# One exponential per score pair, kept in SBUF, in the attention stage of a float32 encoder

## The chip, the cores and the metric

The kernel runs on one core of a Trainium2 chip. The metric is the device time of one execution in microseconds (us), the median over runs. A core has five engines that run their own instruction streams side by side: TensorE (PE; its weight loads are listed as PEld), VectorE (DVE), ScalarE (ACT), GpSimd (POOL) and the queue of SyncE (SP) that issues the transfers. They meet through semaphores alone, written out by hand here. SBUF and PSUM are the two on-chip memories; PSUM has eight banks, and TensorE writes its products there.

## What is computed

Two request groups, 2048 and 512 tokens of width 1024, go through a trunk of two layers with the same weights. The first layer holds the attention that the change touches: 12 heads, queries and keys 96 wide, values 64 wide, no mask.

```python
def one_block(qblk):
    s = jnp.einsum('bqhd,bkhd->bhqk', qblk, k, preferred_element_type=jnp.float32) * scale
    p = jax.nn.softmax(s, axis=-1)
    return jnp.einsum('bhqk,bkhd->bqhd', p.astype(v.dtype), v)
```

Beside it each layer has a small attention over 256 memory rows, a SiLU gate and an output projection; the second layer mixes tokens in chunks of 128 in place of the attention. All is float32. To keep float32's accuracy on TensorE, an operand x is split into a high half, x rounded to the type fp32r, and a low half, x minus the high one, and products of halves are summed.

## The kernel before, in words

The program is a chain of stages with a barrier between them: latents (norms and the down projections), heads (queries, keys and values), attention, and then for each layer the gate with the memory attention and the output projection, with the token mixer between the layers. Only `attention` (line 932) is touched.

In attention the work is cut into chunks: 12 heads times 5 blocks of 512 queries, 60 in all. Four of the five blocks of a head are of the long request and run over 2048 keys, the fifth is of the short one and runs over 512. A unit is one pair of key tiles (256 keys) against the 512 queries of the chunk. A long chunk has 8 units and a short one 2, which makes 48 x 8 + 12 x 2 = 408 units. Scores are held keys by queries, as a tile of 128 partitions by 2 x 512 columns: two PSUM banks. There are two such pairs of banks, `sc0` and `sc1`, used in turn.

What each engine does for a unit:

- TensorE: `scores` (lines 1086 to 1102), six matmuls of 512 columns into `sc`, with a 97th row that subtracts the query's maximum; `maximum` (1104), up to two matmuls for the maxima of a later chunk, 22 pieces ahead; `value` (1115), four matmuls, two with the high half `ph` of the exponentials (128 rows of v: high and low) and two with the low half `pl`, whose v has a row of ones. In step t the order is scores of unit t+1, maximum, value of unit t-2. Scores of a unit wait on `p_lo`, the low half of the unit before the last, since that one was the last to read the same banks.
- ScalarE: `exps` (1175) waits for the scores, for a free slot of `ph` (ring of four: the values of unit t-4 done, and the sum over it done), and takes the exponential of the scores twice: once rounded into `ph` (line 1180), once in float32 in place, back into the score banks (line 1181). Once a chunk `upper` and `total_hi` copy results of the chunk before.
- VectorE: `low_of` (1284) waits for the second exponential and writes `pl` = banks minus `ph` (line 1288); then `maxima` (1271) reduces two banks of the maxima, 512 columns each. Once a chunk it forms the negated maxima `neg` (line 1282) and a sum `half` (1293).
- GpSimd: adds `ph` of the chunk's units into `acc` (line 1254), one add of 128 x 1024 for each unit but the first, all in SBUF. Once a chunk: `fold` (1224), `total_lo` (1230) and `join` (1238), of 512 columns each.
- SyncE's queue: loads of keys, values and queries, and stores of the results.

The order is written out in the `step` functions of the engines; no planner is involved.

Of the kernel before, what the change touches and what calls it, by code (L numbers as in the profile page):

```python
# [6 lines left out]
ALU = mybir.AluOpType  # L7
ACT = mybir.ActivationFunctionType
# [4 lines left out]
P = 128  # L13
# [15 lines left out]
BLK = 512  # L29


def f32(ap):

    return ap.bitcast(F32)
# [40 lines left out]
def after(eng, sem, value):  # L75

    if not isinstance(value, int) or value > 0:
        eng.wait_ge(sem, value)
# [826 lines left out]
def before(c, by):  # L905

    return Chunk(c.n - by)
# [9 lines left out]
def run_chunks(eng, step):  # L917

    for n in range(Chunk.COUNT):
        step(Chunk(n))  # L920


def max_pieces(c, t):


    at = 2 * (c.g0 + t) + Chunk.LEAD
    head, rest = at // Chunk.PIECES, at % Chunk.PIECES
    ahead = Chunk(head * Chunk.PARTS + min(rest // 16, Chunk.PARTS - 1))
    return ahead, [at - ahead.mx0, at - ahead.mx0 + 1] if ahead.exists() else []


def attention(nc, K, qT, kT, vS, omix, sums_out):

    SCALE = float(QK) ** -0.5
# [3 lines left out]
    with Space(nc, "at") as s:  # L938
        kt = s.sb("kt", [QK + 1, 2, 2, TOK], F32R)
        qt = s.sb("qt", [QK + 1, 4, 2, BLK], F32R)  # L940
        v = s.sb("v", [P, 2, TILES, VR + 1], F32R)
        pick = s.sb("pick", [P, 98], F32R)
        ph = s.sb("ph", [P, 4, 2, BLK], F32R)
        pl = s.sb("pl", [P, 4, 2, BLK], F32R)
        acc = s.sb("acc", [P, 2, 2 * BLK])
# [10 lines left out]
        sc = [s.ps(f"sc{u}", [P, 2, BLK]) for u in range(2)]  # L956
# [26 lines left out]
        def keys_loaded(c):  # L983

            return 16 * sum(len(list(key_pieces(n))) for n in range(c.head % 2, c.head + 1, 2))

        def stored(c):

            return c.half * 48 - (16 if c.slot == 0 else 0)

        def has_before(c):

            return c.n > 0

        def free_of_sum(c, t):

            if c.g0 + t < 4:
                return 0
            u, at = unit(c.g0 + t - 4)
            return u.sum0 + max(at, 1)  # L1000

        with nc.Block() as block:
# [83 lines left out]
            def _(pe):  # L1086
                def scores(c, t):
                    if t == 0:
                        pe.wait_ge(row_in[c.slot], c.half * 64 + 64)
                        if c.part == 0:  # L1090
                            pe.wait_ge(kl_load[c.kv], keys_loaded(c))
                    g = (c.g0 + t) % 2
                    after(pe, p_lo, c.g0 + (t - 1))
                    for b in range(2):
                        ks = slice((c.tile0 + 2 * t + b) * P, (c.tile0 + 2 * t + b + 1) * P)
                        pe.matmul(sc[g][:, b, :], kt[:, c.kv, 0, ks], qt[:, c.quad, 0, :], start=True,  # L1096
                                  stop=False)
                        pe.matmul(sc[g][:, b, :], kt[0:QK, c.kv, 0, ks], qt[0:QK, c.quad, 1, :], start=False,  # L1098
                                  stop=False)
                        m = pe.matmul(sc[g][:, b, :], kt[0:QK, c.kv, 1, ks], qt[0:QK, c.quad, 0, :],  # L1100
                                      start=False, stop=True)
                    m.then_inc(scored, 1)
# [38 lines left out]
                maximum(c0, range(c0.pieces))  # L1141
                maximum(c0.ahead(1), range(Chunk.LEAD - 16))
                scores(c0, 0)

                def finish_values(c):
# [27 lines left out]
            @block.scalar  # L1173
            def _(act):
                def exps(c, t):
                    g = (c.g0 + t) % 4
                    act.wait_ge(scored, c.g0 + (t + 1))
                    after(act, valued, c.g0 + (t - 3))
                    after(act, summed, free_of_sum(c, t))
                    act.activation(ph[:, g], sc[g % 2][:], ACT.Exp, scale=SCALE).then_inc(p_hi, 1)  # L1180
                    act.activation(sc[g % 2][:], sc[g % 2][:], ACT.Exp, scale=SCALE).then_inc(p_in, 1)  # L1181

                def take_low(n, slot, waits):
                    act.copy(low[:, slot, :], o_lo[0:ROW_HI + 1, :]).then_inc(low_in, 1)

                def upper(c):
                    act.wait_ge(valued, c.g0 + c.pairs)
                    after(act, half_in, c.n)
                    act.copy(up[:], o_hi[VH:2 * VH, :]).then_inc(up_in, 1)
                    if c.n >= 2:  # L1190
                        act.wait_ge(o_out[c.slot], stored(c))
                        act.wait_ge(o_in, c.n - 1)
                    act.copy(low[:, c.slot, :], o_lo[0:ROW_HI + 1, :]).then_inc(low_in, 1)

                def total_hi(c):
                    act.wait_ge(folded, c.n + 1)
                    after(act, tot_mm, c.n - 1)
                    act.copy(tot_hi[:, c.slot, :], tot[:, c.slot, :]).then_inc(tot_hi_in, 1)

                def step(c):  # L1200
                    prev = before(c, 1)
                    for t in range(c.pairs):
                        exps(c, t)
                        if has_before(c) and t == 1:
                            upper(prev)
                        if has_before(c) and t == (2 if c.pairs == 8 else 1):
                            total_hi(prev)

                run_chunks(act, step)
                last = Chunk(Chunk.COUNT - 1)  # L1210
                upper(last)
                total_hi(last)
                act.wait_ge(tot_mm, last.n + 1)
                act.wait_ge(o_out[1 - last.slot], stored(last) + (16 if last.slot == 0 else 0)
                            - (16 if last.slot == 1 else 0) + (48 if last.slot == 1 else 0))
                act.copy(low[ROW_HI:ROW_HI + 1, 1 - last.slot, :], o_lo[ROW_HI:ROW_HI + 1, :]
                         ).then_inc(low_in, 1)
# [51 lines left out]
            @block.vector  # L1269
            def _(dve):  # L1270
                def maxima(c, pieces):
                    for n in pieces:
                        dve.wait_ge(mx_mm, c.mx0 + (n + 1))
                        dve.tensor_reduce(mx[:, n:n + 1], mxp[n % 2][:], AX.X, ALU.max).then_inc(mx_in, 1)  # L1274
                    if len(pieces) and pieces[-1] == c.pieces - 1:
                        dve.wait_ge(mx_in, c.mx0 + c.pieces)
                        dve.tensor_reduce(m4[:], mx[:, 0:c.pieces].rearrange("p (q n) -> p q n", q=4),
                                          AX.X, ALU.max).then_inc(m4_in, 1)
                        dve.wait_ge(m4_in, c.n + 1)
                        if c.n >= 2:  # L1280
                            dve.wait_ge(row_in[c.slot], c.half * 64)
                        dve.tensor_scalar(neg[:, c.slot, :], m4[:], -1.0, None, ALU.mult).then_inc(neg_in, 1)

                def low_of(c, t):
                    g = (c.g0 + t) % 4
                    dve.wait_ge(p_in, c.g0 + (t + 1))
                    after(dve, valued, c.g0 + (t - 3))
                    dve.tensor_tensor(pl[:, g], sc[g % 2][:], f32(ph[:, g]), ALU.subtract).then_inc(p_lo, 1)  # L1288

                def halves(c):  # L1290
                    dve.wait_ge(up_in, c.n + 1)
                    after(dve, o_in, c.n)
                    dve.tensor_tensor(half[:], o_hi[0:VH, :], up[:], ALU.add).then_inc(half_in, 1)  # L1293

                dve.memset(f32(kt[QK:QK + 1, :, 0, :]), 1.0).then_inc(const_in, 1)
                dve.memset(f32(v[:, :, :, 2 * VH:2 * VH + 1]), 1.0).then_inc(const_in, 1)
                dve.memset(f32(v[:, :, :, 2 * VH + 1:VR + 1]), 0.0).then_inc(const_in, 1)
                dve.memset(f32(pick[:, 0:ROW_HI]), 0.0).then_inc(const_in, 1)
                dve.memset(f32(pick[:, ROW_HI:ROW_HI + 1]), 1.0).then_inc(const_in, 1)
                maxima(Chunk(0), range(16))  # L1300
                maxima(Chunk(1), range(Chunk.LEAD - 16))

                def step(c):
                    for t in range(c.pairs):
                        low_of(c, t)
                        if has_before(c) and t == 1:
                            halves(before(c, 1))
                        maxima(*max_pieces(c, t))

                run_chunks(dve, step)  # L1310
                halves(Chunk(Chunk.COUNT - 1))
# [941 lines left out]
```

## Time and profile before

| | |
|---|---|
| median of 3 runs | 3508.45 us (3508.15 to 3511.12) |
| the profiled execution's own time | 3507.9 us |
| its span in the profile | 3505.9 us |
| TensorE busy | 3293.0 us, 94% |
| VectorE busy | 2003.7 us, 57% |
| ScalarE busy | 1685.7 us, 48% |
| GpSimd busy | 1391.6 us, 40% |
| granted TensorE clock, mean | 0.968 |

The shares are means over all stages. GpSimd is busy at 80 to 90% in the slices of the page that hold the attention (roughly 525 to 1725 us of the span) and nearly idle after them. "Idle before" in a row is the time that the engine stood still just ahead of these instructions, and the name behind the arrow is what it was waiting for. A matmul's busy time is modelled and overlaps the next one's, so the pace of TensorE is read from start to start.

### The profile page before, as it was taken

Reading aid. Unit: us, or ns where it says so; the run is one execution under the profiler, and the core shown is the slowest. Engines: PE = TensorE matmul, PEld = TensorE weight load, DVE = VectorE, ACT = ScalarE, POOL = GpSimd, SP = SyncE. Lnnn points to the kernel's source line nnn. Section 1 sums busy time; section 2 is a strip of 40 time slices with the busy share of each in tenths; the row PEclk is TensorE's granted clock in tenths of the full one; section 3 lists DMA queues with packets and bytes.
Section 4 is the critical chain, followed back from the end, with each engine's and each line's share of the span. In section 5 each row is a group of like instructions: output and inputs, shape, how many; then the busy total and the mean of one; then the engine's idle time right before and its main releaser. Section 6 shows DMA issues by size and latency. Waiting matters only on the chain. (4 is left out here: it accounts for less than half of the span.)

```text
span 3505.9 us, 47874 instructions
## 1 busy us (share of the span) xinstructions
PE 3293.0 (94%) x17708; PEld 2785.0 (79%) x17708; DVE 2003.7 (57%) x2897; ACT 1685.7 (48%) x2412; POOL 1391.6 (40%) x914
## 2 busy tenths in 40 slices
PE   8969969999999999999799996996999979999899
PEld 8968847777777777777589996885888869999787
DVE  4447768888888888888543333443333343333432
ACT  4446637777777777777644443102222234444200
POOL 1148748888888888888600000000000010000000
PEclk9979979999999999999999998998999979999999
DMA  7768882323232122321233225884222253222565
GB/s 282 258 238 312 309 245 49 66 64 67 64 67 49 45 62 63 68 62 26 108 133 107 85 88 164 223 231 181 89 91 96 101 194 130 91 87 83 154 194 160
DMA packets 380211, 454.50 MB, mean 130 GB/s; under 512 B 51704, under 2 KB 317304, under 8 KB 367728
## 3 DMA queue, kind: packets, MB, share of 16 engines
q1 hardware_dynamic: 380016, 451.91, 41.8%
q8 instruction: 122, 2.00, 0.2%
q14 instruction: 73, 0.60, 0.1%
HBM read 262.07 MB, written 189.64 MB: 129 GB/s over the span
## 5 line engine op out<-in xcount | busy, mean ns | idle before, releaser
L1254 POOL TENSOR_TENSOR at_acc<-at_acc,at_ph 128x1024 f32<-128x1024 f32 x288 | 690.8, 2398 | 76.8 <-ACT at_ph L1180 55.9
L1180 ACT ACTIVATE at_ph<-at_sc 128x1024 fp32r<-128x1024 f32 x408 | 418.6, 1026 | 321.6 <-PE at_sc L1100 321.2
L1288 DVE TENSOR_TENSOR at_pl<-at_sc,at_ph 128x1024 fp32r<-128x1024 f32 x408 | 498.5, 1222 | 129.6 <-ACT at_sc L1181 129.4
L1274 DVE TENSOR_REDUCE at_mx<-at_mxp 128x1 f32<-128x512 f32 x816 | 522.1, 681 | 24.8 <-PE at_mxp L1111 24.0
L1181 ACT ACTIVATE at_sc<-at_sc 128x1024 f32<-128x1024 f32 x408 | 415.6, 1019 | 0.0
L171 PE MATMUL gm_gate<-gm_h,gm_g_hi 128*128 128x256 f32 x1280 | 366.9, 287 | 0.0
L172 PE MATMUL gm_gate<-gm_h,gm_g_hi 128*128 128x256 f32 x1280 | 362.1, 283 | 0.0
L173 PE MATMUL gm_gate<-gm_h,gm_g_lo 128*128 128x256 f32 x1280 | 361.9, 283 | 0.0
L1096 PE MATMUL at_sc<-at_qt,at_kt 97*128 97x512 f32 x816 | 330.5, 405 | 4.1 <-DVE at_pl L1288 2.1
L1098 PE MATMUL at_sc<-at_qt,at_kt 96*128 96x512 f32 x816 | 324.8, 398 | 0.0
L1125 PE MATMUL at_o_hi<-at_ph,at_v 128*128 128x512 f32 x816 | 322.5, 395 | 2.1 <-DVE at_half L1293 2.1
L1100 PE MATMUL at_sc<-at_qt,at_kt 96*128 96x512 f32 x816 | 322.6, 395 | 0.0
L1127 PE MATMUL at_o_lo<-at_pl,at_v 128*97 128x512 f32 x816 | 321.7, 394 | 0.0
L1595 POOL TENSOR_TENSOR gm_rstd<-gm_mean,all_mhalf 128x4 f32<-128x4 f32 x40 | 40.3, 1007 | 645.3 <-DVE gm_mean L1740 645.3
L1111 PE MATMUL at_mxp<-at_kt,at_qt 96*128 96x512 f32 x816 | 275.6, 410 | 21.5 <-DMA at_kt<-kT 16.8
L171 PE MATMUL ou_acc<-ou_o_hi,ou_og 128*128 128x512 f32 x640 | 252.7, 395 | 41.7 <-DVE ou_o_lo L160 33.4
L172 PE MATMUL ou_acc<-ou_o_lo,ou_og 128*128 128x512 f32 x640 | 251.6, 393 | 0.0
L173 PE MATMUL ou_acc<-ou_o_hi,ou_og 128*128 128x512 f32 x640 | 251.3, 393 | 0.0
L172 PEld LDWEIGHTS gm_gate<-gm_h,gm_g_hi 128*128 128x128 f32 x1280 | 245.5, 192 | 0.9
L171 PEld LDWEIGHTS gm_gate<-gm_h,gm_g_hi 128*128 128x128 f32 x1280 | 245.4, 192 | 0.9
L173 PEld LDWEIGHTS gm_gate<-gm_h,gm_g_lo 128*128 128x128 f32 x1280 | 245.3, 192 | 0.0
L1875 ACT CAST ou_og<-ou_full 128x1024 fp32r<-128x1024 f32 x40 | 42.0, 1049 | 387.6 <-DVE ou_full L1892 387.6
(245 smaller groups left out, 7363.7 us busy)
## 6 DMA issues: line engine op xcount, KB each, us to landing
gm_h<-hT SPq DMA_DIRECT2D x48, 1024.0 KB, 6.9
hT<-lat_n_h SPq DMA_DIRECT2D x24, 1024.0 KB, 6.1
hT<-sg_n_h SPq DMA_DIRECT2D x24, 1024.0 KB, 3.8
qT<-hd_stq SPq DMA_DIRECT2D x60, 384.0 KB, 5.1
kT<-hd_stk SPq DMA_DIRECT2D x60, 384.0 KB, 4.5
at_qt<-qT SPq DMA_DIRECT2D x120, 192.0 KB, 3.0
sgT<-gm_sg SPq DMA_DIRECT2D x80, 256.0 KB, 2.1
ou_o<-omix SPq DMA_DIRECT2D x40, 512.0 KB, 6.4
```

The source lines that it names most:

```text
L171: pe.matmul(out, a_hi, w_hi, start=first, stop=False)
L172: pe.matmul(out, a_hi, w_lo, start=False, stop=False)
L173: return pe.matmul(out, a_lo, w_hi, start=False, stop=last)
L1096: pe.matmul(sc[g][:, b, :], kt[:, c.kv, 0, ks], qt[:, c.quad, 0, :], start=True, stop=False)
L1098: pe.matmul(sc[g][:, b, :], kt[0:QK, c.kv, 0, ks], qt[0:QK, c.quad, 1, :], start=False, stop=False)
L1100: m = pe.matmul(sc[g][:, b, :], kt[0:QK, c.kv, 1, ks], qt[0:QK, c.quad, 0, :], start=False, stop=True)
L1125: pe.matmul(o_hi[:], v[:, c.kv, n, 0:2 * VH], ph[:, g, b, :], start=first and b == 0, stop=last and b == 1)
L1180: act.activation(ph[:, g], sc[g % 2][:], ACT.Exp, scale=SCALE).then_inc(p_hi, 1)
L1181: act.activation(sc[g % 2][:], sc[g % 2][:], ACT.Exp, scale=SCALE).then_inc(p_in, 1)
L1254: pool.tensor_tensor(acc[:, c.slot, :], f32(ph[:, (g - 1) % 4]).rearrange("p b n -> p (b n)") if t == 1 else acc[:, c.slot, :], now, ALU.a ...
L1274: dve.tensor_reduce(mx[:, n:n + 1], mxp[n % 2][:], AX.X, ALU.max).then_inc(mx_in, 1)
L1288: dve.tensor_tensor(pl[:, g], sc[g % 2][:], f32(ph[:, g]), ALU.subtract).then_inc(p_lo, 1)
```

## The change

The exponential is taken once, into a new SBUF tile `p` with a ring of three, and signals `p_in`. ScalarE then waits for its own exponential, and for a free slot of `ph`, and copies `p` into `ph` with rounding. VectorE waits for `p_hi` in place of `p_in`, and subtracts `ph` from `p`; both of its inputs are now in SBUF. TensorE's scores wait for `p_in` in place of `p_lo`. The exponential has a new wait, that the low half of unit t-3 was taken, for the slot of `p`.

```diff
@@ -940,6 +940,7 @@
         qt = s.sb("qt", [QK + 1, 4, 2, BLK], F32R)
         v = s.sb("v", [P, 2, TILES, VR + 1], F32R)
         pick = s.sb("pick", [P, 98], F32R)
+        p = s.sb("p", [P, 3, 2, BLK])
         ph = s.sb("ph", [P, 4, 2, BLK], F32R)
         pl = s.sb("pl", [P, 4, 2, BLK], F32R)
         acc = s.sb("acc", [P, 2, 2 * BLK])
@@ -1090,7 +1091,7 @@
                         if c.part == 0:
                             pe.wait_ge(kl_load[c.kv], keys_loaded(c))
                     g = (c.g0 + t) % 2
-                    after(pe, p_lo, c.g0 + (t - 1))
+                    after(pe, p_in, c.g0 + (t - 1))
                     for b in range(2):
                         ks = slice((c.tile0 + 2 * t + b) * P, (c.tile0 + 2 * t + b + 1) * P)
                         pe.matmul(sc[g][:, b, :], kt[:, c.kv, 0, ks], qt[:, c.quad, 0, :], start=True,
@@ -1174,11 +1175,14 @@
             def _(act):
                 def exps(c, t):
                     g = (c.g0 + t) % 4
+                    u = (c.g0 + t) % 3
                     act.wait_ge(scored, c.g0 + (t + 1))
+                    after(act, p_lo, c.g0 + (t - 2))
+                    act.activation(p[:, u], sc[g % 2][:], ACT.Exp, scale=SCALE).then_inc(p_in, 1)
+                    act.wait_ge(p_in, c.g0 + (t + 1))
                     after(act, valued, c.g0 + (t - 3))
                     after(act, summed, free_of_sum(c, t))
-                    act.activation(ph[:, g], sc[g % 2][:], ACT.Exp, scale=SCALE).then_inc(p_hi, 1)
-                    act.activation(sc[g % 2][:], sc[g % 2][:], ACT.Exp, scale=SCALE).then_inc(p_in, 1)
+                    act.copy(ph[:, g], p[:, u]).then_inc(p_hi, 1)
@@ -1283,9 +1287,9 @@
                 def low_of(c, t):
                     g = (c.g0 + t) % 4
-                    dve.wait_ge(p_in, c.g0 + (t + 1))
+                    dve.wait_ge(p_hi, c.g0 + (t + 1))
                     after(dve, valued, c.g0 + (t - 3))
-                    dve.tensor_tensor(pl[:, g], sc[g % 2][:], f32(ph[:, g]), ALU.subtract).then_inc(p_lo, 1)
+                    dve.tensor_tensor(pl[:, g], p[:, (c.g0 + t) % 3], f32(ph[:, g]), ALU.subtract).then_inc(p_lo, 1)
```

## Rows read from the trace of the kernel before

**Rows 1.** Busy time of the attention stretch: PE, PEld, DVE, ACT, POOL, clock, DMA share, GB/s

```profile
524.00:1717.00 1193.00, 1184.73 (x4974) 906.87 (x4973) 1044.57 (x1379) 884.75 (x991) 1051.52 (x524) 1.00 0.26 56
```

**Rows 2.** Timeline of a steady long chunk: start us, us, engine, line, [idle before]

```profile
1504.67 10.04 POOL L1254 TENSOR_TENSOR at_acc<-at_acc,at_ph 128x1024 f32<-128x1024 f32 x4
...
1505.76 0.40 PE L1096 MATMUL at_sc<-at_qt,at_kt 97*128 97x512 f32 x1
...
1507.35 1.03 ACT L1180 ACTIVATE at_ph<-at_sc 128x1024 fp32r<-128x1024 f32 x1 [0.85 <-PE at_sc L1100]
...
1508.54 0.40 PE L1096 MATMUL at_sc<-at_qt,at_kt 97*128 97x512 f32 x1
...
1509.33 1.23 DVE L1288 TENSOR_TENSOR at_pl<-at_sc,at_ph 128x1024 fp32r<-128x1024 f32 x1 [0.37 <-ACT at_sc L1181]
```

**Rows 3.** Waits in the attention stretch: total us, times, longest us

```profile
POOL at_acc L1254 <- ACT at_ph L1180: 154.1, 100, 45.2
...
PEld at_sc L1096 <- DVE at_pl L1288: 28.0, 53, 1.1
```

**Rows 4.** Lines' instructions in attention: duration ns min/median/max, first and last start us

```profile
L1254 POOL TENSOR_TENSOR at_acc<-at_acc,at_ph x288: 2372/2398/2422, 528.0 to 1710.7; 128x1024 f32<-128x1024 f32 x144
L1254 POOL TENSOR_TENSOR at_acc<-at_ph x60: 2349/2400/2408, 525.2 to 1714.5; 128x1024 f32<-128x1024 f32 x60
...
L1238 POOL TENSOR_TENSOR at_ost<-at_half,at_low x60: 1266/1287/1307, 558.1 to 1724.0; 64x512 f32<-64x512 f32 x60
...
L1288 DVE TENSOR_TENSOR at_pl<-at_sc,at_ph x408: 1207/1225/1226, 523.9 to 1714.5; 128x1024 fp32r<-128x1024 f32 x136
```

**Rows 5.** The same, of forms like the new ones in later stages

```profile
L1773 DVE TENSOR_TENSOR gm_p_lo<-gm_p,gm_p_hi x40: 1224/1225/1226, 1788.3 to 3256.0; 128x1024 fp32r<-128x1024 f32 x40
...
L1875 ACT CAST ou_og<-ou_full x40: 1044/1049/1055, 2147.9 to 3481.3; 128x1024 fp32r<-128x1024 f32 x40
```

**Rows 6.** Timeline of GpSimd at the seam of two chunks

```profile
1021.17 1.29 POOL L1230 TENSOR_TENSOR at_tot_lo<-at_tot,at_tot_hi 128x512 fp32r<-128x512 f32 x1 [0.61 <-ACT at_tot_hi L1198]
1022.42 1.29 POOL L1238 TENSOR_TENSOR at_ost<-at_half,at_low 64x512 f32<-64x512 f32 x1
1023.67 1.29 POOL L1224 TENSOR_TENSOR at_tot<-at_acc 128x512 f32<-128x512 f32 x1
```

**Rows 7.** Timeline of the start of the heads stage, VectorE and GpSimd

```profile
229.17 1.54 POOL L733 TENSOR_TENSOR hd_cosq<-hd_cosq,hd_graw 128x640 f32<-128x640 f32 x1
...
230.24 1.68 DVE L160 TENSOR_TENSOR hd_uq_lo<-all_w_raw,hd_uq_hi 128x1152 fp32r<-128x1152 f32 x1 [9.33 <-ACT hd_uq_hi L155]
...
230.66 2.66 POOL L734 TENSOR_TENSOR hd_sinq<-hd_sinq,hd_graw 128x640 f32<-128x640 f32 x1
...
231.84 1.49 DVE L793 TENSOR_TENSOR hd_gcol<-hd_graw_qk 96x1 f32<-96x1 f32 x1
```

**Rows 8.** Lines L817 and L1282, as in rows 4

```profile
L817 DVE TENSOR_TENSOR hd_mean<-hd_mean,hd_kpms x20: 170/172/554, 246.7 to 475.1; 128x12 f32<-128x12 f32 x20
...
L1282 DVE TENSOR_SCALAR at_neg<-at_m x60: 170/756/1679, 514.8 to 1688.2; 128x4 fp32r<-128x4 f32 x60
```

**Rows 9.** Timeline of the longest run of line L817

```profile
354.49 0.60 POOL L761 TENSOR_TENSOR hd_m<-hd_qn,hd_sinq 128x192 f32<-128x192 f32 x1
...
354.57 0.55 DVE L817 TENSOR_TENSOR hd_mean<-hd_mean,hd_kpms 128x12 f32<-128x12 f32 x1 [0.27 <-DVE hd_mean L814]
```

**Rows 10.** Timeline of a run of line L1282 in attention, beside GpSimd's add

```profile
735.59 2.38 POOL L1254 TENSOR_TENSOR at_acc<-at_acc,at_ph 128x1024 f32<-128x1024 f32 x1
...
737.25 0.75 DVE L1282 TENSOR_SCALAR at_neg<-at_m 128x4 fp32r<-128x4 f32 x1
```

**Rows 11.** A stretch of the heads stage, columns as in rows 1

```profile
350.00:370.00 20.00, 18.75 (x108) 16.36 (x107) 14.77 (x21) 12.06 (x19) 15.63 (x13) 1.00 0.85 301
```

**Rows 12.** Timeline of matmuls at the lower clock, first unit of attention

```profile
519.59 0.63 PE L1098 MATMUL at_sc<-at_qt,at_kt 96*128 96x512 f32 x1
...
520.01 0.63 PE L1100 MATMUL at_sc<-at_qt,at_kt 96*128 96x512 f32 x1
```

## The prediction, made before the changed kernel was run

> **What bounds the kernel now.** I read the page's shares first, then the attention stretch by windows. The reader is to see there that TensorE is busy for 1184.7 of 1193 us, at a granted clock of 1.00, with GpSimd at 1051.5, VectorE at 1044.6 and ScalarE at 884.8 [rows 1]. So TensorE sets the pace, but GpSimd and VectorE are 88% full beside it, with no slack to speak of. The timeline shows the unit: the first score matmul of one unit starts at 1505.76, that of the next at 1508.54, so 2.78 us for twelve matmuls, 0.23 us each [rows 2]. In the waits, scores held up by the low half cost 28.0 us in 53 places [rows 3]; this is the wait that the change shortens. GpSimd's wait for `ph`, 154.1 us in 100 places, is its spare time.
>
> **The part that helps.** The score banks come free after one exponential of 1.03 us [rows 2], no longer after two and a subtraction of 1.22 us. That can give back at most the 28.0 us, and at least nothing, since other waits can move up. ScalarE trades a 1.02 us exponential for a copy from SBUF; the nearest row is a rounding copy of the same size at 1.049 us [rows 5]. It also waits for its own exponential, which no row shows on ScalarE; between nothing and some 0.3 us. I take 0.2, because GpSimd's adds, which wait for each other in the same way, start 2.54 us apart ((10.04 - 2.40) / 3) and take 2.40 [rows 2, 4], a gap of 0.14, and a start-to-start overlap of about 0.1 between ScalarE's two passes is lost too. That makes about 2.3 us a unit, under TensorE's 2.78, so I cost it at nothing; without that cover it would be 0.25 us a unit. The new wait of the exponential for the low half of unit t-3 is old by then. Behind it on ScalarE stand the copies of `upper`, 0.6 us of work a chunk each, which VectorE and GpSimd await; they come no later while the pace is set elsewhere. No transfer is added, and SP's queue keeps its order.
>
> **The part that costs.** VectorE's subtraction reads PSUM and SBUF now, and takes 1207 to 1226 ns, all 408 times, though GpSimd adds beside it nearly always [rows 4]. After the change it reads two SBUF tiles. Taken alone that costs nothing: the same subtraction from SBUF takes 1225 ns in a later stage, where GpSimd is idle [rows 5]. The question is what it costs beside GpSimd's adds, which read and write SBUF too. Three places show it.
>
> First, the start of the heads stage [rows 7]. VectorE's subtraction of two SBUF tiles starts at 230.24, in the middle of a GpSimd operation that ends at 230.71, and ends at 231.92, which is 1.21 us after that end. The next GpSimd operation starts at 230.66, and takes 2.66 us where its twin took 1.54: it ends at 233.32, 1.40 after the subtraction. The tiny VectorE operation behind it, one element for each partition, takes 1.49 us and ends at 233.33, with GpSimd's. Each waited for the other to finish.
>
> Second, a tiny VectorE operation with two SBUF inputs, usually 172 ns, took 554 when GpSimd had started 0.08 us before it, and ended at 355.12, where GpSimd's ended at 355.09 [rows 8, 9].
>
> Third, in attention itself: the negation of the maxima, SBUF to SBUF, takes 170 ns at the least and 756 at the median [rows 8]; the run at 737.25 ends at 738.00, GpSimd's add at 737.97 [rows 10]. So VectorE does get its turn between two adds.
>
> On such conflicts the Trainium skill says (SBUF — State Buffer, "Who interferes with whom") that a VectorE instruction with two SBUF inputs contends with a GpSimd one that reads SBUF, that one with a single SBUF input does not, and that the second to start waits for the whole of the first. By that rule, with whole durations, each subtraction would put its 1.22 us on GpSimd's time; the heads rows above give less, as part of an operation's start hides behind the other.
>
> **The sum.** In turn with a subtraction, GpSimd's time is what counts. From rows 7: the subtraction holds GpSimd for 1.21 us at 1152 columns, so 1.08 at 1024, and the GpSimd operation after it needs 0.14 us less than alone (1.40 against 1.54). A pair is 1.08 + (2.40 - 0.14) = 3.34 us, against 2.54 for an add without one: 0.80 more. That is over TensorE's 2.78.
>
> GpSimd's chain without subtractions: small operations start 1.25 us apart [rows 6]. A long chunk has 7 x 2.54 + 3 x 1.25 = 21.5 us, a short one 2.54 + 3.75 = 6.3. 48 x 21.53 + 12 x 6.29 = 1109 us. The 408 subtractions add 0.80 each: 326. At the seams, VectorE's reductions (1.29 us for the two of a unit) can miss the turn after a small operation, and GpSimd waits for ScalarE there; between nothing and one small operation a chunk, 60 x 1.29 = 77 us; I take 30, nearer to nothing because GpSimd has up to three units in hand. Together 1465 us. Today the same stretch, from the first add at 525.2 to the last join at 1725.3, is 1200 us [rows 4]. So +265 us, on the profiled execution's 3507.9: **3773 us**. Its own time lies 0.55 under the median of the runs, which is nothing beside this.
>
> Bounds: handovers at 0.80 without anything at the seams give 1435, +235, 3743. The full 1.225 us each and 77 at the seams give 1109 + 500 + 77 = 1686, +486, 3994. I stay near the lower end, since rows 7 show this very alternation, and the upper end has no row of its own.
>
> TensorE follows: 2.78 of each 3.4 us. Its clock I keep at 1.00, as in a stretch of the heads stage where 108 matmuls started in 20 us, or 0.19 us apart, with waits between them, and the clock was 1.00 [rows 11]. The 28.0 us of the removed wait are gone either way, and nothing is gained by it: late next is `ph`, whose slot waits for the add.
>
> **Rivals.**
> - *No contention at this size*: the forecast's faster side. The subtraction keeps its 1.22 us and GpSimd its 2.54; TensorE still bounds, and the score waits vanish. At most 28 us less, likeliest some 15 as the reductions' waits stay: 3493. It decides if the two operations interleave. For it: adds are 1024 columns long where rows 9 show tiny ones. Against: rows 7, where both sides were long and both waited. Chance 0.05.
> - *One-sided*: VectorE waits for the add's end, GpSimd is not held. VectorE gets ten turns in a long chunk for eight subtractions, and misses some beside the small operations; half an add a chunk, 60 x 1.3 = 78 us: 3586. Against: GpSimd's 2.66 for 1.54 in rows 7, a single row. Chance 0.07.
> - *Dear handovers*: near the full 1.225 us each, with turns missed at the seams, 3850 to 3994, say 3900. For it: the skewed chain of waits, scores, exponential, copy, subtraction, is closed by rings of three and four. Chance 0.19.
> - *The clock drops* because TensorE now waits in each unit. At the lower level of 1.2 GHz matmuls start 0.42 us apart [rows 12], twelve of them 5.0 us, which exceeds the pair's 3.34: 408 x 5.04 = 2056, +856 us, 4364. Rows 11 speak against it. Chance 0.02.
> - *The change does not do what it says*: the copy or the wait for it costs more than bounded, so that ScalarE sets the pace. It would have to reach 3.4 us a unit from 2.3. Chance below 0.02.
>
> **How the numbers follow.** The alternation as summed, 3743 to 3850, has 0.65; its likeliest value is the prediction. The range, 3700 to 3950, takes in the lower dear handovers, and a little under the bound, for subtractions that fall into GpSimd's own waits; it leaves out the free case, the one-sided one and the clock, some 0.16, and the top of the dear one. A measurement of this kernel can tell about 0.2%, or 7 us, from no change. Faster: the free case, 0.05. Within 0.2%: 0.02, if gain and waits cancel. Slower: the rest, 0.93.
>
> **What would show it.** The subtraction's line, 1225 ns now, at a median of 1.8 us or more, its longest runs near 3.3, and ending about 0.03 us after an add, or 1.08 after. GpSimd's adds at 3 to 3.5 us and not 2.40, and GpSimd above 95% busy in attention, mostly in its waits for the port. A unit on TensorE of 3.4 us, waits of the scores for the exponential or of the values for the low half in place of the old ones, clock 1.00. ScalarE's two passes 1.02 and 1.05 us, idle longer than today. Stages before and after the same. The prediction is wrong if the subtraction stays at 1.22 us, if GpSimd's adds stay at 2.40 while it waits, or if TensorE's clock falls.

## The result, and the profile after

The changed kernel takes 3828.09 us (3826.13 to 3829.81), against 3509.78 for the kernel before in the same series: a ratio of 1.0908, with a 95% interval of 1.0893 to 1.0923. That is 318 us more, where 265 were forecast. The profiled execution took 3829.2 us, with a span of 3827.4.

The attention stretch by windows, columns as in [rows 1]:

```profile
528.00:2046.00 1518.00, 1327.35 (x4976) 976.84 (x4974) 1388.29 (x1377) 936.78 (x990) 1396.24 (x526) 0.92 0.21 44
```

It has grown from about 1195 to 1520 us; no other stage changed. GpSimd is busy for 92% of it, VectorE for 91%, TensorE no longer bounds, and its granted clock is 0.92 where it was 1.00. GpSimd's groups in the stretch, with busy us, mean ns, and idle before:

```profile
L1258 POOL TENSOR_TENSOR at_acc<-at_acc,at_ph 128x1024 f32<-128x1024 f32 x288 | 851.1, 2955 | 39.7 <-ACT at_ph L1185 18.1 <-POOL at_acc L1258 0.9
L1258 POOL TENSOR_TENSOR at_acc<-at_ph 128x1024 f32<-128x1024 f32 x60 | 194.3, 3238 | 125.4 <-ACT at_ph L1185 125.4
L1242 POOL TENSOR_TENSOR at_ost<-at_half,at_low 64x512 f32<-64x512 f32 x60 | 133.1, 2218 | 0.0
L1234 POOL TENSOR_TENSOR at_tot_lo<-at_tot,at_tot_hi 128x512 fp32r<-128x512 f32 x60 | 122.5, 2042 | 2.3 <-ACT at_tot_hi L1202 2.3
L1228 POOL TENSOR_TENSOR at_tot<-at_acc 128x512 f32<-128x512 f32 x60 | 107.3, 1788 | 3.8
```

The work is the same as before, yet each group is longer: 1408.3 us in sum, against 1066.6 by the same groups of the page and stretch of before, 341.7 more, or 0.84 us for each of 408 subtractions. The single lines say how (ns min/median/max, as in [rows 4]):

```profile
L1258 POOL TENSOR_TENSOR at_acc<-at_acc,at_ph x288: 2353/3166/3453, 532.2 to 2033.3; 128x1024 f32<-128x1024 f32 x144
L1258 POOL TENSOR_TENSOR at_acc<-at_ph x60: 2371/3444/3497, 528.6 to 2038.6; 128x1024 f32<-128x1024 f32 x60
...
L1242 POOL TENSOR_TENSOR at_ost<-at_half,at_low x60: 1262/2267/2292, 567.4 to 2049.2; 64x512 f32<-64x512 f32 x60
...
L1292 DVE TENSOR_TENSOR at_pl<-at_p,at_ph x408: 1205/1814/4714, 526.0 to 2037.5; 128x1024 fp32r<-128x1024 f32 x136
```

An add takes 2.35 us when nobody is ahead of it, as before, and 3.4 when it waits for a subtraction, 1.05 more. A subtraction takes 1.21 us, or what is left of GpSimd's operation and 1.08 more. The timeline of a seam shows the turns:

```profile
1506.94 3.44 POOL L1258 TENSOR_TENSOR at_acc<-at_acc,at_ph 128x1024 f32<-128x1024 f32 x1 [0.28 <-ACT at_ph L1185]
...
1509.42 2.04 DVE L1292 TENSOR_TENSOR at_pl<-at_p,at_ph 128x1024 fp32r<-128x1024 f32 x1
1510.34 2.25 POOL L1234 TENSOR_TENSOR at_tot_lo<-at_tot,at_tot_hi 128x512 fp32r<-128x512 f32 x1
...
1512.55 2.38 POOL L1258 TENSOR_TENSOR at_acc<-at_acc,at_ph 128x1024 f32<-128x1024 f32 x1
1512.59 3.43 DVE L1292 TENSOR_TENSOR at_pl<-at_p,at_ph 128x1024 fp32r<-128x1024 f32 x1
...
1514.90 2.26 POOL L1242 TENSOR_TENSOR at_ost<-at_half,at_low 64x512 f32<-64x512 f32 x1
```

The add ends at 1510.38 and the subtraction at 1511.46, 1.08 later. The low half of the total, 1.29 us alone, ends at 1512.59, 1.13 after that. The next subtraction, asked for 0.04 us after an add had begun, ends at 1516.02: again 1.09 after the add's end at 1514.93. And the join ends at 1517.16, 1.14 later. Reductions, which read PSUM, run in between at their old length.

The waits of the stretch, in us in total, times, and the longest (the 48.0 is the wait before the very first add):

```profile
POOL at_acc L1258 <- ACT at_ph L1185: 143.5, 81, 48.0
PEld at_mxp L1112 <- DVE at_mx L1278: 143.2, 208, 3.7
PE at_mxp L1112 <- DVE at_mx L1278: 110.2, 72, 3.2
...
PEld at_o_lo L1136 <- POOL at_tot_lo L1234: 87.1, 47, 2.6
```

The scores, which waited 28.0 us for the low half [rows 3], no longer do. TensorE waits for VectorE's reductions, which stand behind held-up subtractions, and for GpSimd's low half of the total.

### The profile page after: what moved, and what is told of

It is laid out like the page before. It is cut to its first block and busy times, and to the rows that moved or that the text cites. A ratio compares the mean times of both kernels' runs of the same rounds, so it can differ in the third digit from the quotient of the medians.

```text
span 3827.4 us, 48279 instructions
## 1 busy us (share of the span) xinstructions
PE 3432.3 (90%) x17708; PEld 2853.6 (75%) x17708; DVE 2350.0 (61%) x2897; ACT 1739.8 (45%) x2412; POOL 1733.6 (45%) x914
## 5 line engine op out<-in xcount | busy, mean ns | idle before, releaser
L1292 DVE TENSOR_TENSOR at_pl<-at_p,at_ph 128x1024 fp32r<-128x1024 f32 x408 | 812.7, 1993 | 108.1 <-ACT at_ph L1185 104.3
L1258 POOL TENSOR_TENSOR at_acc<-at_acc,at_ph 128x1024 f32<-128x1024 f32 x288 | 851.1, 2955 | 39.7 <-ACT at_ph L1185 18.1
L1181 ACT ACTIVATE at_p<-at_sc 128x1024 f32<-128x1024 f32 x408 | 418.1, 1025 | 581.7 <-PE at_sc L1101 561.3
L1112 PE MATMUL at_mxp<-at_kt,at_qt 96*128 96x512 f32 x816 | 311.9, 448 | 136.6 <-DVE at_mx L1278 112.4
L1185 ACT CAST at_ph<-at_p 128x1024 fp32r<-128x1024 f32 x408 | 428.3, 1050 | 13.0
L1112 PEld LDWEIGHTS at_mxp<-at_kt,at_qt 96*128 96x128 f32 x816 | 164.9, 202 | 253.1 <-DVE at_mx L1278 152.9
L1126 PE MATMUL at_o_hi<-at_ph,at_v 128*128 128x512 f32 x816 | 345.2, 423 | 8.7 <-DVE at_half L1297 5.0
L1099 PE MATMUL at_sc<-at_qt,at_kt 96*128 96x512 f32 x816 | 347.0, 425 | 0.0
L1101 PE MATMUL at_sc<-at_qt,at_kt 96*128 96x512 f32 x816 | 345.7, 424 | 0.0
L1128 PE MATMUL at_o_lo<-at_pl,at_v 128*97 128x512 f32 x816 | 342.4, 420 | 0.0
L1258 POOL TENSOR_TENSOR at_acc<-at_ph 128x1024 f32<-128x1024 f32 x60 | 194.3, 3238 | 125.4 <-ACT at_ph L1185 125.4
```

The costliest lines, as they stand in the source:

```text
L1112: pe.matmul(mxp[n % 2][:], qt[0:QK, c.quad, 0, qn * P:(qn + 1) * P], kt[0:QK, c.kv, 0, kb * BLK:(kb + 1) * BLK], start=True, stop=True).th ...
L1181: act.activation(p[:, u], sc[g % 2][:], ACT.Exp, scale=SCALE).then_inc(p_in, 1)
L1185: act.copy(ph[:, g], p[:, u]).then_inc(p_hi, 1)
L1258: pool.tensor_tensor(acc[:, c.slot, :], f32(ph[:, (g - 1) % 4]).rearrange("p b n -> p (b n)") if t == 1 else acc[:, c.slot, :], now, ALU.a ...
L1292: dve.tensor_tensor(pl[:, g], p[:, (c.g0 + t) % 3], f32(ph[:, g]), ALU.subtract).then_inc(p_lo, 1)
```

## The experiments

**Are GpSimd's adds the cause?** The first two runs cut the adds to 32 columns, in the changed kernel and in the one before; `acc` starts as ones, and the sum over keys is left out for the other columns.

```diff
-                            pool.tensor_tensor(acc[:, c.slot, :], ...
+                            few = slice(0, 32)
+                            pool.tensor_tensor(acc[:, c.slot, few], ...
```

> The changed kernel with GpSimd's adds cut from 1024 columns to 32, so the sum over keys is left out but for 32 columns (the other columns hold a constant). Fold, the low half of the total and the join stay at 512 columns. Theory A (turns at the memory port between VectorE's two-input subtraction and GpSimd's adds make the whole loss): the subtraction's median falls from 1.81 us to 1.22 to 1.25, the stretch of attention goes to TensorE's own pace, some 1170 to 1200 us, and the time is 3480 to 3515 us. Rival B (the loss is in the new chain: a copy that waits for its own exponential, the ring of three, or the subtraction from SBUF itself): the time stays above 3650 us and the scores or values still wait.

> The kernel before with the same cut of GpSimd's adds to 32 columns. It gives the floor that the first run is to be held against. Theory A: nothing changes against the kernel before, 3500 to 3512 us, since GpSimd held nobody up; the difference to the first run is then what the earlier release of the score banks is worth by itself, 0 to 28 us in favour of the first run. Rival B: the first run is slower than this one by over 100 us.

Measured: 3504.6 us for the changed kernel with small adds (ratio to the kernel before 0.9994, 0.9984 to 1.0003), and 3506.4 for the kernel before with them (0.9996, 0.9987 to 1.0006). The whole loss is gone with the adds' length. The two agree within their uncertainty, so the earlier release of the score banks, with all else that the change does, is worth about nothing. The small add is a good probe of the turns. First the changed kernel with it, then the page of the kernel before with it:

```profile
L1259 POOL TENSOR_TENSOR at_acc<-at_acc,at_ph x288: 253/1292/1295, 530.8 to 1708.8; 128x32 f32<-128x32 f32 x144
...
L1293 DVE TENSOR_TENSOR at_pl<-at_p,at_ph x408: 1211/1226/1670, 525.8 to 1713.4; 128x1024 fp32r<-128x1024 f32 x136
```

```profile
L1289 DVE TENSOR_TENSOR at_pl<-at_sc,at_ph 128x1024 fp32r<-128x1024 f32 x408 | 499.1, 1223 | 129.3 <-ACT at_sc L1181 127.4
```

An add of 0.25 us takes 1.29 at the median, since `ph` releases it and the subtraction at the same moment, and it loses. It shows as busy time, not as idle. It costs nothing here: GpSimd has room.

**Which accesses collide?** Each add replaced by a memset of a wider `acc`, 2560 columns, which only writes; the sum over keys is left out.

```diff
-                            pool.tensor_tensor(acc[:, c.slot, :], ...
+                            pool.memset(acc[:, c.slot, :], 1.0).then_inc(summed, 1)
```

> The changed kernel with each of GpSimd's adds replaced by a memset of 2560 columns, which only writes SBUF; by the memsets of 2048 columns of the page before (1.80 us) it takes about 2.25 us, near the add's 2.40. The sum over keys is left out. Theory A1 (only GpSimd's reads collide with the second input of VectorE): the memsets keep their length and the subtraction is at 1.22 us beside them, the three small operations a chunk still wait, time 3490 to 3540 us. Theory A2 (any GpSimd access to SBUF collides): the memsets are drawn out by 0.8 us each, and the time is about 3740 to 3790 us.

Measured: 3602.0 us, ratio 1.0275 (1.0252 to 1.0298). The time lies in neither range; the rows decide for A1. The lines of the memset and of the negation, and the memset's group with its idle time:

```profile
L1258 POOL MEMSET at_acc<- x348: 2229/2237/2265, 528.2 to 1810.8; 128x2560 f32 x174
...
L1283 DVE TENSOR_SCALAR at_neg<-at_m x60: 170/2037/2073, 516.2 to 1780.9; 128x4 fp32r<-128x4 f32 x60
```

```profile
L1258 POOL MEMSET at_acc<- 128x2560 f32 x348 | 778.7, 2238 | 324.4 <-ACT at_ph L1185 312.4
```

A stretch of its timeline, GpSimd and VectorE:

```profile
1199.07 1.29 POOL L1242 TENSOR_TENSOR at_ost<-at_half,at_low 64x512 f32<-64x512 f32 x1
1199.14 2.30 DVE L1289 TENSOR_TENSOR at_pl<-at_p,at_ph 128x1024 fp32r<-128x1024 f32 x1
...
1200.29 6.96 POOL L1258 MEMSET at_acc<- 128x2560 f32 x3
...
1202.88 2.04 DVE L1283 TENSOR_SCALAR at_neg<-at_m 128x4 fp32r<-128x4 f32 x1
1202.95 1.96 DVE L1289 TENSOR_TENSOR at_pl<-at_p,at_ph 128x1024 fp32r<-128x1024 f32 x1
...
1204.10 1.28 DVE L1275 TENSOR_REDUCE at_mx<-at_mxp 128x1 f32<-128x512 f32 x2
...
1205.30 1.22 DVE L1289 TENSOR_TENSOR at_pl<-at_p,at_ph 128x1024 fp32r<-128x1024 f32 x1
```

No memset is drawn out, 2265 ns at most, and the subtraction at 1205.30 takes its 1.22 us beside one. The subtraction at 1199.14 waits for the join, which reads SBUF: it ends at 1201.44, 1.08 after it. The negation, 0.17 us of work, is different: its record lasts 2.04 us beside the memsets. But the subtraction behind it starts 0.07 us after it, and the reduction behind that 1.15 us later, as after a subtraction that nothing holds up. So VectorE went on, and only the ends of the two, at 1204.92 and 1204.91, came late. Beside adds it does stand still: in the kernel before, the instruction behind a negation starts 0.67 us after it at the median, and beside the memsets 0.08.

The Trainium skill says (SBUF — State Buffer, "Who interferes with whom") that a VectorE instruction with two SBUF inputs contends with a GpSimd one that reads SBUF, not with one that only writes it, and that one in a two-port mode contends with GpSimd and then blocks fully. The subtractions agree with the first half. The prediction told that rule without the exception for two-port modes. Whether the negation, which has one SBUF input, runs in such a mode no row says; that it is held up at all would fit, that VectorE goes on behind it beside a memset does not, and here the measurement decides.

What is left, 94 us, comes with GpSimd idle for over 300 us of the stretch. Two waits of TensorE's weight loads in this run, and then the one of the run with small adds to hold them against:

```profile
PEld at_mxp L1112 <- DVE at_mx L1275: 85.1, 231, 0.7
PEld at_sc L1097 <- DMA at_qt<-at_neg: 32.9, 35, 2.9
```

```profile
PEld at_mxp L1112 <- DVE at_mx L1279: 42.4, 140, 0.4
```

The late end of the negation holds back the transfer of its result, and the scores of the next chunk wait for that, 32.9 us in 35 places; in the changed kernel it is 0.5. The maxima come later too. I return to this below.

**Release of the banks, in the full kernel.**

```diff
-                    after(pe, p_in, c.g0 + (t - 1))
+                    after(pe, p_lo, c.g0 + (t - 1))
```

> The changed kernel with TensorE's scores waiting for the low half again, as before the change, so that only the move to SBUF is left. Theory A (GpSimd's turns bound): the earlier release of the banks is worth little once GpSimd bounds, so 3828 to 3860 us. Rival C (the release of the banks carries part of the load, because the subtraction now ends late): over 3900 us, with the scores waiting for the low half for over 100 us in total.

Measured: 3818.6 us, 1.0880 (1.0857 to 1.0903), just under the range of theory A and, within the intervals, the same as the changed kernel. The waits of TensorE's weight loads:

```profile
PEld at_sc L1097 <- DVE at_pl L1292: 194.5, 158, 3.8
...
PEld at_mxp L1112 <- DVE at_mx L1278: 59.4, 86, 2.0
```

The scores do wait for the low half again, as rival C had it, and the wait for the maxima is 59.4 us in place of 143.2. But the time is far from C's 3900 us, and rival C falls: it matters little at which of the two waits TensorE stands.

**The wait at the total.** TensorE's `total(prev)` moved from step 3 to step 5.

```diff
-                        if t == 3 and has_before(c):
+                        if t == 5 and has_before(c):
```

> The changed kernel with TensorE's two matmuls of the total of the chunk before moved from step 3 to step 5 of a long chunk. In the changed kernel TensorE stands there for GpSimd's low half of the total, 87.1 and 68.7 us in total on its two queues, and GpSimd stands for 97 us in all, mostly at the second unit of a chunk. Theory S (that stand is what starves GpSimd at the seams): the stand falls below 20 us, GpSimd's gaps to 30 to 60 us, and the time to 3760 to 3800 us. Rival R (the starving comes from VectorE's reductions, late behind its subtractions): only the place of the wait moves, and the time stays at 3815 to 3835 us.

Measured: 3841.3 us, 1.0954 (1.0936 to 1.0972). TensorE's waits for the low half of the total fall from 87.1 us to 7.5, and those for the maxima rise from 143.2 to 221.3. Theory S falls, R holds in kind, at slightly more than it gave.

**Half the dose.** Even units as before the change, odd units as after it.

```diff
+                    if g % 2:
+                        u = g // 2
...
+                        act.activation(p[:, u], sc[1][:], ACT.Exp, scale=SCALE).then_inc(p_in, 1)
+                        act.wait_ge(p_in, c.g0 + (t + 1))
...
+                        act.copy(ph[:, g], p[:, u]).then_inc(p_hi, 1)
+                        return
```

> Half the dose: odd units in the form of the changed kernel (one exponential into SBUF, then a rounding copy, the subtraction from SBUF), even units in the form before (two exponentials, the subtraction from PSUM). 204 of 408 subtractions can meet GpSimd. GpSimd alone, gaps within its chain included, needs some 1081 us; at 0.84 us a meeting that makes 1252 us, over TensorE's 1198. Theory A (the loss begins where GpSimd's chain outgrows TensorE's, plus up to 97 us at the seams): attention 1252 to 1350 us, 3560 to 3660 us, nearer to 3600. Rival L (the loss is proportional to the number of subtractions from SBUF): half of 318, 3668 us.

Measured: 3637.8 us, 1.0377 (1.0359 to 1.0394): +130, 41% of the loss at half of the subtractions, inside the range of theory A, toward its upper end. In one trace the two forms stand side by side:

```profile
L1298 DVE TENSOR_TENSOR at_pl<-at_sc,at_ph x204: 1202/1224/1227, 523.3 to 1835.1; 128x1024 fp32r<-128x1024 f32 x102
L1298 DVE TENSOR_TENSOR at_pl<-at_p,at_ph x204: 1209/1226/4347, 526.0 to 1837.6; 128x1024 fp32r<-128x1024 f32 x102
```

The form that reads PSUM never takes over 1227 ns; the one that reads SBUF twice takes up to 4347.

**One exponential without SBUF.**

```diff
-                    act.activation(ph[:, g], sc[g % 2][:], ACT.Exp, scale=SCALE).then_inc(p_hi, 1)
                     act.activation(sc[g % 2][:], sc[g % 2][:], ACT.Exp, scale=SCALE).then_inc(p_in, 1)
+                    act.wait_ge(p_in, c.g0 + (t + 1))
+                    act.copy(ph[:, g], sc[g % 2][:]).then_inc(p_hi, 1)
...
-                    dve.wait_ge(p_in, c.g0 + (t + 1))
+                    dve.wait_ge(p_hi, c.g0 + (t + 1))
```

> One exponential alone, without SBUF: ScalarE takes it in place in the score banks, waits for itself, copies it rounded into ph, and VectorE subtracts from the banks as before; scores wait for the low half as before. All other parts are the kernel before. Theory A: neither the single exponential nor ScalarE's wait for itself costs anything that TensorE sees; the unit's chain grows by 0.1 to 0.15 us, which may add 0 to 15 us at the score waits, so 3505 to 3523 us, and the subtraction stays at 1.22 us. Rival B: over 3600 us.

Measured: 3546.5 us, 1.0108 (1.0091 to 1.0125): 38 us more, over the range of A and far under that of B. A pair of ScalarE's passes in the kernel before, a pair in this run, and this run's wait for the low half:

```profile
1205.10 1.03 ACT L1180 ACTIVATE at_ph<-at_sc 128x1024 fp32r<-128x1024 f32 x1 [1.33 <-PE at_sc L1100]
1206.02 1.02 ACT L1181 ACTIVATE at_sc<-at_sc 128x1024 f32<-128x1024 f32 x1
```

```profile
1203.55 1.01 ACT L1180 ACTIVATE at_sc<-at_sc 128x1024 f32<-128x1024 f32 x1 [0.73 <-PE at_sc L1100]
1204.59 1.01 ACT L1182 CAST at_ph<-at_sc 128x1024 fp32r<-128x1024 f32 x1
```

```profile
PEld at_sc L1096 <- DVE at_pl L1289: 65.5, 91, 1.3
```

ScalarE's second pass starts 1.04 us after its first where it started 0.92 after, for the wait for itself. The chain from scores to free banks is 0.12 us longer, the waits for the low half go from 28.0 us [rows 3] to 65.5, and the time by 38. So the single exponential does cost something while the banks are held. I take it that the early release pays this back in the first run, and that the agreement of the first two is made of both; no run has the small adds with the banks held, so that is not shown by itself.

**Can the aim be had without SBUF?** The seam work of the kernel before moved one or two steps back (`total_hi` and `total_lo` after step 3, `total` at step 5).

> The kernel before with only the seam work moved: ScalarE's and GpSimd's halves of the total after step 3 in place of 2, TensorE's total at step 5 in place of 3, for long chunks. It asks whether the 28 us of score waits, which the change aimed at, can be had without SBUF. If ScalarE's work at the seam makes them, 5 to 20 us less than before, 3490 to 3503 us. If TensorE's waits only move to the maxima, as the two runs with 32-column adds suggest (3504.6 and 3506.4 us), within 5 us of the kernel before.

Measured: 3512.6 us, 1.0015 (1.0005 to 1.0025). Nothing is gained. A second try took out the negation's wait for its turn [rows 8], by letting the reduction negate its result:

```diff
-                        dve.tensor_reduce(m4[:], ..., AX.X, ALU.max).then_inc(m4_in, 1)
...
-                        dve.tensor_scalar(neg[:, c.slot, :], m4[:], -1.0, None, ALU.mult).then_inc(neg_in, 1)
+                        dve.tensor_reduce(neg[:, c.slot, :], ..., AX.X, ALU.max, negate=True).then_inc(neg_in, 1)
```

> The kernel before with the negated maxima taken by the reduction itself, which negates its result, in place of a reduction and a multiplication from SBUF; the multiplication's 0.56 us mean, of which 0.17 is work and the rest its turn behind GpSimd's add, is gone: 60 x 0.6 = 34 us of VectorE's time. If VectorE's lateness at that place holds TensorE up (waits for the maxima 23.5 us, for the low half 28.0), 5 to 20 us less, 3488 to 3503 us; if VectorE catches up anyway, within 4 us of the kernel before.

Measured: 3505.1 us, 0.9991 (0.9982 to 1.0000). At most two thousandths; VectorE catches up anyway.

**Whose time counts?** The memsets made me doubt the forecast's central step, that GpSimd's chain sets the pace: they lost 94 us while GpSimd was busy for 1022 us only. Adds of 512 columns (half of the sum left out) ask it directly.

> The changed kernel with GpSimd's adds cut to 512 of 1024 columns, so that half of the sum over keys is left out. Each subtraction still meets an operation of GpSimd. GpSimd's chain falls by 348 x 1.1 = 383 us, to some 1081 - 383 + 342 = 1040 us, below TensorE's 1198. Theory A (the loss is GpSimd's chain outgrowing TensorE's): 3505 to 3560 us, though the adds still show 1 us of waiting each. Rival V (VectorE's waits for its turn make the loss, 1.2 us a subtraction at full length, 0.6 at half): half of the loss stays, 3620 to 3680 us.

Measured: 3577.4 us, 1.0190 (1.0174 to 1.0205): +68, between the two. GpSimd is busy for 1018 us in all, so these 68 us are not its chain. TensorE's weight loads wait longer for the maxima, against 42.4 us with small adds:

```profile
PEld at_mxp L1112 <- DVE at_mx L1279: 93.9, 209, 1.7
```

Then the last two runs: VectorE relieved in the changed kernel, and loaded, without any turns, in the one before.

```diff
-                        dve.tensor_reduce(mx[:, n:n + 1], mxp[n % 2][:], AX.X, ALU.max).then_inc(mx_in, 1)
+                        dve.tensor_reduce(mx[:, n:n + 1], mxp[n % 2][:, 0:64], AX.X, ALU.max).then_inc(mx_in, 1)
```

```diff
+                        if n % 2:
+                            dve.tensor_reduce(spare[:], mxp[1][:, 0:64], AX.X, ALU.max)
```

> The changed kernel with VectorE's reductions of the maxima cut from 512 columns to 64 (the maximum is taken over an eighth of the keys, and the exponential's scale is a twentieth, so that nothing overflows). VectorE is relieved by about 816 x 0.45 = 370 us; GpSimd's adds keep their full length and every subtraction still meets them. Theory A (GpSimd's chain, 1081 us by itself and 0.84 us a meeting, sets the pace): GpSimd cannot go under some 1424 us, so 3730 to 3800 us. Theory V, taken up after the runs with memsets and with half adds, which lost 94 and 68 us while GpSimd's chain was under TensorE's (VectorE's own waits for its turn set the pace, since it was 92% full before): most of the loss goes, 3510 to 3600 us.

> The kernel before with one more reduction of 64 columns from PSUM for each unit, whose result nobody uses: 408 x 0.2 = some 80 us more for VectorE, with no wait for a turn anywhere. Theory V (before the change VectorE already has nearly nothing to spare, so its lateness is paid one to one): 50 to 80 us more than the kernel before, 3560 to 3590 us. Theory A (TensorE sets the pace before, VectorE's 1045 of 1193 us leave room): under 20 us more, 3508 to 3528 us.

Measured: 3764.8 us for the relieved one (1.0731, 1.0713 to 1.0749), and 3518.2 for the loaded one (1.0038, 1.0024 to 1.0052). With 380 us taken off VectorE (0.47 us of 816 reductions) only 63 of the 318 us go. The window of the relieved kernel's attention, and GpSimd's wait for the exponentials (the 45.0 is before its first add):

```profile
528.00:1980.00 1452.00, 1277.37 (x4955) 969.31 (x4953) 1112.35 (x1374) 933.58 (x989) 1408.18 (x525) 0.92 0.21 45
```

```profile
POOL at_acc L1258 <- ACT at_ph L1185: 54.9, 15, 45.0
```

GpSimd is busy for 97% and VectorE for 77%. GpSimd's chain is the floor, at +257 us, and VectorE's tightness is the rest. The loaded kernel paid 10 us for 408 x 0.215 = 88 us of extra reductions: evenly spread, lateness of VectorE is absorbed. Theory V, that it is paid one to one, falls both times.

## Why the prediction was right, point by point

- **The mechanism.** Each held the other up, as in [rows 7] and [rows 9], on 1024 columns as on few. Shown by the timeline, by the 32-column adds that take the loss away, and by the half dose.
- **The handover.** Forecast at 0.80 us a subtraction; GpSimd's busy time grew by 0.84. The price by whole durations, 1.22, was too high: an operation that waits loses about 1.05 of the other's 1.22 us, as its own start goes on meanwhile. In the relieved kernel the figure is 0.88 ((1424.2 - 1066.6) / 408, by its groups).
- **Whose time counts.** GpSimd's, as forecast, but not alone. The relieved kernel gives it +257 us, where the sum without the seams gave +235.
- **The seams were mis-sized**: 30 us allowed, with a bound of 77. In the changed kernel GpSimd waits for `ph` for 143.5 us, 95.5 after its first add; in the relieved one, where VectorE is early, for 54.9 us, of which 9.9 after its first add. The step that failed is that GpSimd "has up to three units in hand". At the seams it has not: held-up subtractions make VectorE's reductions late, TensorE waits up to 3.7 us for them, and the exponentials dry up.
- **The sum, term by term.** From the first add to the end of the last join the stretch is 1523 us long, where 1465 were forecast. The waits at the seams are 65 us over their term and the handovers 16 (341.7 against 326). What is left, 1086 us, is GpSimd's chain without either, which had been put at 1109: 23 too long, and so the total missed by less than the seams did.
- **A subtraction can lose two turns.** Longest runs near 3.3 us were expected; the longest is 4.7.
- **GpSimd above 95% busy** did not come, 92%; it needed VectorE relieved. Nor did the waits that were named, of the scores for the exponential or of the values for the low half (3.0 us in all): TensorE stands for the maxima and for the low half of the total, and has a unit each 3.7 us on average (1520 us for 408) and not 3.4.
- **ScalarE's wait for itself** was costed at nothing, under TensorE's pace. The step looked at ScalarE's load, and not at the chain through the banks: alone it costs 38 us. In the change as a whole it seems to cancel against the earlier release, for which the forecast allowed 0 to 28 us.
- **TensorE's clock** was kept at 1.00, by a stage that waits in shorter pieces [rows 11]; it fell to 0.92 in the stretch, where TensorE stands for up to 3.2 us at a time for the maxima. The prediction had named a falling clock as one of the signs of being wrong, so by its own words this step failed, though not the mechanism. The runs do not make it the cause of the loss: with the banks released late the stretch has 0.95 and the time is the same, and with half adds it has 0.99 and 68 us are lost. What it costs by itself no run separates.
- **What stays open** is why 68 us are lost with half adds, and 94 with memsets, since GpSimd's chain had room in both. Where they are lost the waits say: against the run with small adds, TensorE's weight loads wait for the maxima 51.5 us longer with half adds and 42.7 with memsets, and there 32.9 for the transfer of the negated maxima as well. Waits for a turn come in lumps of 1 to 2 us, at the seams above all, while the load of the last run was spread evenly; that lumps are what costs is argued, not shown.

## What to carry to other kernels

Before moving an operand from PSUM to SBUF to free a bank, look at who else reads SBUF while the instruction runs: with both inputs in SBUF, VectorE and GpSimd take turns, and a pair costs nearly the sum of both. A profile books such waiting as busy time, so look for one line with a minimum and a median far apart. And price a saved wait by removing it: the 28 us that the score banks seemed to cost did not come back. With small adds the change takes that wait away, but the weight loads' wait for the maxima goes from 31.3 us to 42.4, ScalarE's pair of passes is longer, and the time stays the same.

## What was unexpected of the hardware

- An operation held up at its start is recorded as busy: 1.29 us for a 32-column add that takes 0.25 us alone.
- VectorE's negation of 128 x 4 values, SBUF to SBUF, is recorded for 2.04 us beside memsets on GpSimd, and a subtraction right behind it ends late with it; yet the instructions behind them start at their usual times. Beside adds the instruction behind a negation starts late as well (0.67 us at the median). A two-input subtraction of 128 x 1024 with no negation before it takes its 1.22 us beside a memset.
- A ScalarE pass that waits by semaphore for the pass before it starts 1.04 us after it where it would start 0.92 after; 0.12 us.
